# A mixture-of-experts head whose router products are dealt out among the gate product

### What is the reference?

```python
def grouped_moe(x, router_w, router_bias, w1, w3, w2):
    xt = x.reshape(-1, d)
    scores = jax.nn.sigmoid((xt @ router_w).astype(F32))      # 16 experts in 4 groups
    sel = scores + router_bias.astype(F32)
    grp = sel.reshape(-1, N_EXPERT_GROUPS, EXPERTS_PER_GROUP)
    grp_score = jnp.sum(lax.top_k(grp, TOP_K)[0], axis=-1)
    top_group = jnp.argmax(grp_score, axis=-1)
    ...
    y = jnp.einsum('etf,efd->td', h, w2)
```

### Which lines change?

The router products of one half of the tokens go into the first gate tile and those of the other half into the second: two slices of k ahead of each group of three wide matmuls. The logits move from bank Q[0] to Q[2], the first half of the gate product from Q[2], Q[3] to Q[0], Q[1], and the second half the other way. The ranks product moves from behind the third gate tile to behind the fifth. ScalarE and VectorE split three tiles before they wait for the logits; the orders of the other splits, of the gates and of the slots change as the diff shows.

```diff
         def moe_pe(pe, st):
-            logits = Q[0][:, 0:2 * TT * N_EXPERTS].rearrange("p (t j e) -> p t j e", t=TT, j=2)
-            before(pe, Q[0])
+            logits = Q[2][:, 0:2 * TT * N_EXPERTS].rearrange("p (t j e) -> p t j e", t=TT, j=2)
+            before(pe, Q[2])
             pe.wait_ge(dve_did["start lo"], dve_did.at("start lo", "router"))
-            for tt in range(TT):
-                for k in range(KC):
-                    input_ready(pe, st, [tt])(k)
-                    nc.tensor.matmul(logits[:, tt, :, :], x_hi[:, k, tokens(tt)], rw[:, k, :, :], start=k == 0, stop=False, skip_group_check=True)
-                    last = nc.tensor.matmul(logits[:, tt, 0, :], x_lo[:, k, tokens(tt)], rw[:, k, 0, :], start=False, stop=k == KC - 1,
-                                            skip_group_check=True)
-            last.then_inc(pe_did["logits"], pe_did.next("logits", st))
-            after(Q[0], ("dve", ("logits", st)))
+
+            def router(tt, k):
+                input_ready(pe, st, [tt])(k)
+                nc.tensor.matmul(logits[:, tt, :, :], x_hi[:, k, tokens(tt)], rw[:, k, :, :], start=k == 0, stop=False, skip_group_check=True)
+                last = nc.tensor.matmul(logits[:, tt, 0, :], x_lo[:, k, tokens(tt)], rw[:, k, 0, :], start=False, stop=k == KC - 1,
+                                        skip_group_check=True)
+                if tt == TT - 1 and k == KC - 1:
+                    last.then_inc(pe_did["logits"], pe_did.next("logits", st))
+                    after(Q[2], ("dve", ("logits", st)))
+
             for half in range(2):
                 for part in range(4):
                     ...
                     for tt in range(TT):
-                        b = Q[2 * (1 - half) + tt]
+                        b = Q[2 * half + tt]
                         before(pe, b)
+                        if half == 0 and part == 0:
+                            input_ready(pe, st, [tt])(0)
                         for j in range(SLABS_PER_TILE):
                             k = SLABS_PER_TILE * part + j
+                            if half == 0 and part < TT:
+                                for r in range(2):
+                                    router(part, 2 * (SLABS_PER_TILE * tt + j) + r)
                             mm = three_by_token(b[:, :], x_hi[:, k, tokens(tt)], x_lo[:, k, tokens(tt)], slab_of(n, SLAB * j), k == 0, k == KC - 1)
...
-                    if half == 0 and part == 2:
+                    if half == 1 and part == 0:
                         ranks_pe(pe, st)
...
         def moe_act(act, st):
-            split_hi(act)
+            split_hi(act, 3)
             act.wait_ge(dve_did["logits"], dve_did.at("logits", st))
             nc.scalar.activation(routing[:, 0:32], routing[:, 480:512], ACT.Tanh, scale=0.5).then_inc(
                 act_did["router tanh"], act_did.next("router tanh", st))
-            split_hi(act)
+            split_hi(act, 1)
             for tt in range(TT):
                 nc.scalar.activation(x_rows_hi[:, tt, :], x[:, tt, :], ACT.Copy).then_inc(act_did["x_hi"], act_did.next("x_hi", st, "rows", tt))
+            tanh_of_gate(0)
             split_hi(act)
-            tanh_of_gate(0)
             split_hi(act)
             tanh_of_gate(1)
...
         def moe_dve(dve, st):
+            split_lo(dve, 3)
             dve.wait_ge(pe_did["logits"], pe_did.at("logits", st))
-            nc.vector.tensor_reduce(routing[:, 480:512], Q[0][:, 0:2 * TT * N_EXPERTS].rearrange("p (t j e) -> p t e j", t=TT, j=2),
+            nc.vector.tensor_reduce(routing[:, 480:512], Q[2][:, 0:2 * TT * N_EXPERTS].rearrange("p (t j e) -> p t e j", t=TT, j=2),
                                     AX.X, ALU.add).then_inc(dve_did["logits"], dve_did.next("logits", st))
-            split_lo(dve)
             gates = route_dve(dve, st)
-            split_lo(dve)
+            split_lo(dve, 1)
+            gates()
             slots_dve(dve, st)
-            split_lo(dve)
-            gates()
             for tt in range(TT):
                 dve.wait_ge(act_did["x_hi"], act_did.at("x_hi", st, "rows", tt))
                 nc.vector.tensor_tensor(x_rows_lo[:, tt, :], x[:, tt, :], x_rows_hi[:, tt, :].bitcast(F32), ALU.subtract).then_inc(
...
             split_lo(dve)
             dve.wait_ge(pe_did["gathered"], pe_did.at("gathered", st, "gates"))
             nc.vector.tensor_copy(slot_gate, Q[0][:, 0:4 * SLOT_TILES]).then_inc(dve_did["xg_lo"], dve_did.next("xg_lo", st, "gates"))
+            split_lo(dve)
             split_lo(dve)
```

More of the change, by code:

```diff
@@ L880, in tanh_of_gate @@
                     act.wait_ge(pe_did["ple gate"], pe_did.at("ple gate", st, half, tt))
-                    nc.scalar.activation(ple_tanh[:, tt, half_of(half)], Q[2 * (1 - half) + tt][:, :], ACT.Tanh, scale=0.5).then_inc(
+                    nc.scalar.activation(ple_tanh[:, tt, half_of(half)], Q[2 * half + tt][:, :], ACT.Tanh, scale=0.5).then_inc(
                         act_did["ple tanh"], act_did.next("ple tanh", st, half, tt))
-            split_hi(act)
+            split_hi(act, 3)
             act.wait_ge(dve_did["logits"], dve_did.at("logits", st))
@@ L897, in moe_act @@
                 n = min(2, SLOT_TILES - 2 * i)
-                nc.scalar.activation(slots_turned[:, 2 * i:2 * i + n, :], bank(Q[(2, 3, 1)[i]])[:, 0:n, :], ACT.Copy).then_inc(
+                nc.scalar.activation(slots_turned[:, 2 * i:2 * i + n, :], bank(Q[(1, 2, 3)[i]])[:, 0:n, :], ACT.Copy).then_inc(
                     act_did["xg_hi"], act_did.next("xg_hi", st, "turned", i))
@@ L933, in gather_pe @@
             for i in range(3):
-                before(pe, Q[(2, 3, 1)[i]])
+                before(pe, Q[(1, 2, 3)[i]])
                 for j in range(2 * i, min(2 * i + 2, SLOT_TILES)):
                     for tt in range(TT):
-                        last = nc.tensor.transpose(bank(Q[(2, 3, 1)[i]])[:, j % 2, tokens(tt)], slots[:, tt, j * P:(j + 1) * P], column("ident", 0, P))
+                        last = nc.tensor.transpose(bank(Q[(1, 2, 3)[i]])[:, j % 2, tokens(tt)], slots[:, tt, j * P:(j + 1) * P], column("ident", 0, P))
                 last.then_inc(pe_did["gathered"], pe_did.next("gathered", st, "turned", i))
-                after(Q[(2, 3, 1)[i]], ("act", ("xg_hi", st, "turned", i)))
+                after(Q[(1, 2, 3)[i]], ("act", ("xg_hi", st, "turned", i)))
             for i in range(4):
```

### What did one profiled run look like?

How to read it: one execution, slowest core, us unless ns; L and a number is a source line. 1 busy time by engine, 2 the same in 40 slices (tenths; PEclk the granted TensorE clock), 3 DMA queues, 4 the chain that set the end, 5 groups by cost and what they waited for, 6 DMA issues and landing times.

```text
span 2175.4 us, 29214 instructions
## 1 busy us (share of the span) xinstructions
PE 2125.6 (98%) x11050; PEld 1787.4 (82%) x11050; DVE 1474.7 (68%) x1981; ACT 1208.1 (56%) x1653; POOL 3.2 (0%) x10
## 2 busy tenths in 40 slices
PE   8999999998999999999999999999999999999999
PEld 5788888777878888887998889888887888898887
DVE  7875578886767557888766558965567655576554
ACT  4454467774655456777545446754458544545443
POOL 0000000000000000000000000000000000000000
PEclk9999999999999999999999999999999999999999
DMA  6445589995425568998546554565542655455552
GB/s 255 165 165 185 195 280 361 357 354 202 138 78 179 196 208 314 354 357 326 166 164 209 183 188 148 172 213 187 187 159 78 212 186 189 162 195 179 193 193 97
DMA packets 123835, 453.19 MB, mean 208 GB/s; under 512 B 14000, under 2 KB 14128, under 8 KB 122928
## 3 DMA queue, kind: packets, MB, share of 16 engines
q1 hardware_dynamic: 122688, 445.92, 59.1%
q0 software_dynamic: 720, 5.24, 0.7%
q10 hardware_dynamic: 288, 0.16, 0.0%
HBM read 450.22 MB, written 1.05 MB: 207 GB/s over the span
## 4 chain that ended last, share of the span: by engine, by line
PE 86%; DVE 8%; DMA 3%; ACT 2%; issue 1%; SPq 0%; ACTq 0%; DVEq 0%
PE bank L318 23%; PE bank L320 22%; PE bank L319 22%; DVE w_lo L291 3%; PE bank L311 3%; PE bank L312 3%; PE bank L313 3%; DMA raw<-in_stream 3%; ACT w_hi L284 1%; PE bank L672 1%; PE bank L2518 1%; PE bank L439 1%; PE bank L2634 1%; DVE scr L1907 1%; PE bank L1112 1%
## 5 line engine op out<-in xcount | busy, mean ns | idle before, releaser
L291 DVE TENSOR_TENSOR w_lo<-raw,w_hi 128x1024 fp32r<-128x1024 f32 x824 | 983.5, 1222 | 490.7 <-ACT w_hi L284 485.4
L284 ACT ACTIVATE w_hi<-raw 128x1024 fp32r<-128x1024 f32 x824 | 857.9, 1058 | 642.1 <-PE bank L320 512.8
L318 PE MATMUL bank<-w_hi,x_hi 128*128 128x512 f32 x1088 | 427.1, 393 | 1.6 <-DVE x_lo L580 1.0
L320 PE MATMUL bank<-w_hi,x_lo 128*128 128x512 f32 x1088 | 423.6, 389 | 0.0
L319 PE MATMUL bank<-w_lo,x_hi 128*128 128x512 f32 x1088 | 423.5, 389 | 0.0
L318 PE MATMUL bank<-w_hi,c_hi 128*128 128x512 f32 x890 | 349.1, 392 | 6.5 <-issue 4.4
L320 PE MATMUL bank<-w_hi,c_lo 128*128 128x512 f32 x890 | 347.5, 390 | 0.0
L319 PE MATMUL bank<-w_lo,c_hi 128*128 128x512 f32 x890 | 347.3, 390 | 0.0
L318 PEld LDWEIGHTS bank<-w_hi,x_hi 128*128 128x128 f32 x1088 | 205.7, 189 | 43.2 <-DVE x_lo L580 1.3
L320 PEld LDWEIGHTS bank<-w_hi,x_lo 128*128 128x128 f32 x1088 | 205.3, 189 | 42.5
L319 PEld LDWEIGHTS bank<-w_lo,x_hi 128*128 128x128 f32 x1088 | 205.7, 189 | 41.0
(11 more groups left out here) (405 smaller groups left out, 1865.6 us busy)
## 6 DMA issues: line engine op xcount, KB each, us to landing
raw<-in_stream SPq DMA_DIRECT2D x839, 512.0 KB, 4.3
ln_rows<-in_ln POOLq DMA_DIRECT2D x4, 1024.0 KB, 4.9
scr<-in_s SPq DMA_DIRECT2D x3, 512.0 KB, 9.1
x_room<-in_xt SPq DMA_DIRECT2D x2, 512.0 KB, 5.8
w_room<-in_window SPq DMA_DIRECT2D x1, 1024.0 KB, 16.3
x<-in_x POOLq DMA_DIRECT2D x1, 1024.0 KB, 7.4
out_x<-x SPq DMA_DIRECT2D x4, 256.0 KB, 2.4
par<-in_par SPq DMA_DIRECT2D x1, 730.0 KB, 14.2
```

What stands on the lines that cost most here:

```text
L284: nc.scalar.activation(w_hi[:, n % RING, :], raw[:, n % RING, :], ACT.Copy).then_inc(hi_done, 1)
L291: nc.vector.tensor_tensor(w_lo[:, n % RING, :], raw[:, n % RING, :], w_hi[:, n % RING, :].bitcast(F32), ALU.subtract).then_inc(lo_done, 1)
L318: nc.tensor.matmul(out, xh, hi, start=start, stop=False)
L320: return nc.tensor.matmul(out, xl, hi, start=False, stop=stop)
```

### How long did it take before?

| | |
|---|---|
| median of 3 runs | 2178.8 us (2177.35 to 2179.89) |
| profiled execution | 2177.15 us, span 2175.4 us |
| TensorE (PE) busy | 2125.6 us, 98% |
| VectorE (DVE) busy | 1474.7 us, 68% |
| ScalarE (ACT) busy | 1208.1 us, 56% |
| w_lo pass on VectorE (line 291), one tile | 1222 ns mean, x824 |
| chain that ended last | PE 86%, DVE 8%, DMA 3%, ACT 2% |

### What happened to the run time?

Slower: a run takes 1.3% more time than it did.

The changed kernel takes 2205.9 us (median of 5, 2203.9 to 2211.6) where the kernel before takes 2178.8 us: a ratio of 1.0129, 95% interval 1.0118 to 1.0140, 27 us slower. The prediction was 2191 us, 2186 to 2196.

A forecast was written before the change was run, and what follows sets the result against it. TensorE was taken to bound the mixtures' heads. Per mixture 1.1 + 5.1 + 1.3 - 1.7 = 5.8 us, or 6.2 us with the chance of a remaining slow stretch; twice, 12 us, giving 2191 us, range 2186 to 2196.

The forecast's parts named there:

- The late split: In each mixture's head, tile 8's w_lo behind slots and both row passes makes TensorE stand still for 5.1 us.
- The start: At each head's start, the router waits until Q[2] is free after the first x_lo pass: 1.1 us a mixture.
- The clock in the mixed tiles: Router matmuls among wide ones in each head: clock probably stays up; one in three chance the slow stretch stays (0.6 us).
- The slow stretch behind tile 8: After TensorE's stop at tile 8 in each head, another stretch of slow clock was expected, costing about 1.3 us.
- The give-back: In each head, the slow clock (0.54 for 3.4 us) behind the narrow router matmuls should go, saving about 1.7 us.
- The rival that the experts' waits would absorb the loss: Experts' later waits on the weight stream absorb TensorE's stop, leaving 2177.6 us; given little, with 0.03 for faster, 0.04 same.

### Why was the prediction wrong?

The direction was right and the loss was less than half of what it is: 12 us predicted, 27 us measured. The main cause of the measured outcome is two stops of TensorE in each mixture's head (the stretch from the router to the gather), 2.9 us at its start and 5.0 us at gate tile 8, and the half clock that follows them. In the profiled execution the two heads took 27.9 us longer: in 16.7 us of it TensorE stood still (15.8 us at these stops, 0.9 us in the gather), and 11 us is the clock. Most of the clock is one stretch of 20.5 us in the first mixture, where the mixed narrow and wide products stood right behind the first stop. With the start filled by added wide matmuls and the late split put back, the kernel took 2182.9 us instead of 2205.9, with the mixed order untouched: 23 of the 27 us went, although the 2.9 us at each start were still paid, as work.

- **The late split: right in mechanism and size.** The prediction said that tile 8's w_lo, behind ranks, slots and rows, would stop TensorE for 5.1 us. It was 5.0 us in both mixtures, and putting the pass back ahead of the slots removed it, with the half clock behind it, and took 10.2 us off the kernel.
- **The start: the step that failed first.** The prediction priced it at 1.1 us, the wait for bank Q[2], where the router's logits now go. It was 2.9 us. Bank Q[2] is 1.0 of them: with the router's products put back in one run ahead of the gate product, that wait alone was left at the start. The other 1.9 us are the w_lo pass of gate tile 2: the text took tiles 2 and 3 to be split before the head begins, while VectorE splits them behind x_lo, at 104.8 to 107.1 in the changed kernel. In the kernel before the router's products ran over that pass. The change took that cover away. The trace of the kernel before shows the two passes at 105.34 to 107.69, and no wait beside them, because the router hid them.
- **The clock in the mixed tiles: the larger miss.** The prediction said that among wide matmuls the clock "probably stays up", and priced the other case at 1.7 us. Both were wrong, for one reason: it judged the mixed order by itself and not by what comes before it. With TensorE busy up to it, the mixed order ran at 1.00 throughout. Behind a stop of 2.9 us TensorE ran at 0.50 for 20 and 3.4 us in the two mixtures of the changed kernel, and for 17 and 10 us in those of the same kernel with only the late split put back. In the changed kernel that is 8.5 us lost beyond the router's old slow stretch in the first mixture and nothing in the second. With a tile of wide matmuls between stop and mixture the clock was back after 3.4 us of work, in both mixtures.
- **The slow stretch behind tile 8.** 1.3 us were given; 5.1 and 3.3 us at half clock cost 2.6 and 1.7 us. The trace of the kernel before has a stop of such a length; its rows follow below.
- **The give-back did not come about in the changed kernel.** The router's old slow stretch, 1.7 us a mixture, would have gone with the mixed order, and did go where the start was filled with added matmuls. There it was less than the 2.9 us that the filling took.
- **The rival that the experts' waits would absorb the loss** did not show: the heads lost 27.9 us and the whole span 29.8 us. TensorE's waits for c_lo among the experts grew instead, from 6.7 to 8.8 us.

The stop in the kernel before lies between the mixtures: TensorE stands still for 4.7 us up to 503.05, and behind that the clock is at half for 6.8 us more. That would have given a price of about 3 us for such a stop, where 1.3 us were put down without a row.

```profile
503.00:506.40 3.40, 2.75 (x10) 2.31 (x11) 3.24 (x6) 1.97 (x3) 0.00 (x0) 0.50 0.00 0
506.40:509.80 3.40, 3.40 (x9) 2.63 (x9) 3.26 (x8) 1.11 (x2) 0.53 (x1) 0.51 0.00 0
```

How long the half clock lasts behind a stop when mixed products follow is not settled: the same instructions gave 20 us in one execution and 17 in another, 3.4 and 10 in the second mixture. That the mixed order prolongs it rests on these four heads against the two with a wide tile between, and on the mean clock of the other executions of these kernels, which goes the same way.

The Trainium skill ("TensorE: Matmul & The Clock Gate", section "What's actually happening") states that the clock gate of the array knows just two settings, half and full; the stretches here agree, with 0.50 and 1.00, and values between them fit stretches that hold both. The same page (section "Why this matters for your kernels") advises against long idle gaps between bursts of matmuls. The trace agrees for the stop of 5.0 us. Half clock also followed the stops of 2.9 us, which are shorter than the gaps it warns of, and it came without any gap: behind 3.5 us of narrow products back to back the kernel before was granted 0.54.

### What carries over to other kernels?

Before small work is moved off the front of a stage, look at what other engines do under it: a wait that no row shows may be hidden by exactly that work. When a pass is moved in one engine's order, list what now stands ahead of it and when its reader comes; that sum was right here to 0.1 us. Price a stop of TensorE with the clock behind it, and don't put thin work right after one: let wide matmuls run first.

### What did the runs show of the hardware?

- Narrow products (32 and 16 columns) in groups of four between groups of three wide ones (512 columns) did not lower a full clock in any of the six heads (profiled, of three kernels) that entered them without a stop or with a tile of wide work between. Right behind a stop of 2.9 us the same order ran at half clock for 3.4 to 20 us, in four heads.
- A stop of 1.0 us followed by 3.5 us of narrow products gave about 7 us of half clock in all four heads (profiled, of two kernels), the same narrow products without the stop 3.4 us in both.
- The gather's opening, 20 products of 4 columns in 2.3 us, was followed by a slow stretch in the kernel before (0.56) and by none in the kernel with the start filled and the tiles split early (1.00), with the same instructions. Whether such thin work lowers the clock depends on more than the work itself; what it depends on was not tried.
- A wait that the profile puts down to "issue", with TensorE idle for 2.86 us, was two waits on VectorE passes, 1.0 us for x_lo and 1.9 us for the first gate tile's w_lo.
